# Which weight pieces are cast from fp32 in the third group of layer 0, and when the background casts of layer 1 run

**Profiler page.** The page is one execution under the profiler, slowest core; times in us unless marked ns, Lnnn a source line. Parts: engine busy times, 40 slices in busy tenths (PEclk is TensorE's granted clock), DMA queues, the critical chain, the costliest instruction groups (busy, mean ns, idle before and its releaser), DMA issues.

```text
span 2933.3 us, 50238 instructions; the slowest of 8 cores (2890.4 to 2933.3 us)
## 1 busy us (share of the span) xinstructions
PE 2770.5 (94%) x16034; PEld 1399.8 (48%) x16034; DVE 1587.0 (54%) x3578; ACT 1533.1 (52%) x3770; POOL 196.3 (7%) x336
## 2 busy tenths in 40 slices
PE   3778998989899999999999999999899999999997
PEld 1444544445454545545455545444454545454444
DVE  2435644646455555546555565556555655555544
ACT  2545534545354555545454655555554655555544
POOL 1000001100000000000000000000000000000000
PEclk9889999999999999999999999999999999999999
DMA  9598887564846546353625332443334242342446
GB/s 176 83 145 178 195 239 137 135 188 119 200 136 177 171 116 201 115 187 123 225 87 201 116 130 101 144 146 105 128 106 182 90 171 88 122 164 87 161 144 230
DMA packets 115641, 436.28 MB, mean 149 GB/s; under 512 B 18732, under 2 KB 45324, under 8 KB 80216
## 3 DMA queue, kind: packets, MB, share of 16 engines
q0 software_dynamic: 89024, 335.80, 41.8%
q1 hardware_dynamic: 26360, 97.28, 9.5%
HBM read 442.32 MB, written 79.22 MB: 178 GB/s over the span
## 4 chain that ended last, share of the span: by engine, by line
PE 86%; DMA 10%; DVE 2%; issue 1%; ACT 1%; POOL 0%; DVEq 0%; SPq 0%; ACTq 0%; POOLq 0%
PE ps_all L1146 29%; PE ps_all L1128 29%; PE ps_all L801 10%; PE ps_all L1070 8%; DMA s_wup<-w_up 2%; PE ps_all L1001 2%; PE ps_all L587 2%; PE ps_all L952 2%; DMA s_wout<-w_out 2%; DMA s_h<-x_p 1%; DMA h_mid<-s_h 1%; PE ps_all L1015 1%; DMA s_h<-h_mid 1%; PE ps_all L953 1%; PE ps_all L954 1%
## 5 line engine op out<-in xcount | busy, mean ns | idle before, releaser
L1146 PE MATMUL ps_all<-s_wdn,s_aT 128*128 128x512 bf16 x4288 | 1042.4, 382 | 15.4 <-ACT s_aT L1133 6.0
L1150 DVE TENSOR_TENSOR s_h<-s_h,ps_all 128x512 f32<-128x512 f32 x1072 | 735.4, 686 | 587.7 <-PE ps_all L1146 567.3
L1128 PE MATMUL ps_all<-s_xn2T,s_wup 128*128 128x512 bf16 (+2 forms) x4608 | 1018.7, 366 | 26.3 <-DMA s_wup<-w_up 17.2
L1128 PEld LDWEIGHTS ps_all<-s_xn2T,s_wup 128*128 128x128 bf16 x4608 | 446.7, 98 | 488.1 <-issue 40.1
L1132 ACT ACTIVATE s_relu<-ps_all 128x512 f32<-128x512 f32 (+2 forms) x576 | 326.3, 566 | 595.5 <-PE ps_all L1128 581.6
L1146 PEld LDWEIGHTS ps_all<-s_wdn,s_aT 128*128 128x128 bf16 x4288 | 407.6, 98 | 475.8 <-issue 53.8
L1133 ACT ACTIVATE s_aT<-s_relu 128x512 bf16<-128x512 f32 (+2 forms) x576 | 345.7, 600 | 42.0 <-PE ps_all L1146 5.7
L801 PE MATMUL ps_all<-s_win,s_xnT 128*128 128x512 bf16 (+1 forms) x1632 | 317.8, 347 | 17.7 <-DMA s_win<-w_in 13.3
L976 ACT ACTIVATE s_P<-ps_all,s_stat 128x256 bf16<-128x256 f32 x520 | 239.1, 475 | 61.6 <-DVE s_stat L966 61.6
L575 ACT ACTIVATE s_xhat<-s_h 128x1024 bf16<-128x1024 f32 x135 | 142.3, 1054 | 214.7 <-DVE s_h L1073 158.5
L1070 PE MATMUL ps_all<-s_wout,s_mixT 128*128 128x512 bf16 x1072 | 251.5, 383 | 2.5 <-ACT s_mixT L1020 2.5
(11 more groups left out here) (126 smaller groups left out, 1873.8 us busy)
## 6 DMA issues: line engine op xcount, KB each, us to landing
s_wup<-up_bf POOLq DMA_DIRECT2D x128, 1024.0 KB, 6.1
s_wdn<-dn_bf POOLq DMA_DIRECT2D x128, 1024.0 KB, 6.9
h_mid<-s_h SPq DMA_DIRECT2D x34, 512.0 KB, 8.3
s_h<-h_mid SPq DMA_DIRECT2D x34, 512.0 KB, 5.6
s_h<-x_p SPq DMA_DIRECT2D x32, 512.0 KB, 9.3
s_wup<-w_up POOLq DMA_DIRECT2D x16, 1024.0 KB, 17.0
s_wdn<-w_dn POOLq DMA_DIRECT2D x16, 1024.0 KB, 16.5
y_p<-s_h SPq DMA_DIRECT2D x32, 512.0 KB, 4.2
```

Source lines behind the costliest of these rows:

```text
L1128: r = e.matmul(ps_t[bk][:, 0:n], lhsT=wup_t[s][:, k, fc * 128:(fc + 1) * 128], rhs=x2[:, k, 0:n], start=(k == 0), stop=(k == 7))
L1146: r = e.matmul(ps_t[db][:], lhsT=aT[:, fc, j * 128:(j + 1) * 128], rhs=wdn_t[s][:, fc, hf * 512:(hf + 1) * 512], start=(fc == 0), stop=(fc ...
L1150: dve(lambda e, hf=hf, db=db: e.tensor_tensor(out=h_t[hs][:, hf * 512:(hf + 1) * 512], in0=h_t[hs][:, hf * 512:(hf + 1) * 512], in1=ps_t[d ...
```

**Old kernel.**

| | before |
|---|---|
| time, median of three runs (lowest, highest) | 2934.66 us (2930.7, 3368.12) |
| the profiled execution: its time, its span | 2935.18 us, 2933.3 us |
| spans of the eight cores | 2890.4 to 2933.3 us |
| TensorE (PE) busy, share of the span | 2770.5 us, 94% |
| VectorE (DVE), ScalarE (ACT), GpSimd (POOL) busy | 54%, 52%, 7% |
| chain that ended last | PE 86%, DMA 10%, DVE 2% |
| software_dynamic DMA queue (the one GpSimd issues to) | 335.80 MB, 41.8% of 16 engines' span |
| hardware_dynamic DMA queue (SyncE) | 97.28 MB, 9.5% |

**Task.**

```python
def _mlp(h, g, w_up, w_down):                 # w_up (1024, 4096), w_down (4096, 1024), fp32
    xn = _rmsnorm(h, g)
    a = jax.nn.relu(jnp.einsum('btd,df->btf', xn, w_up))
    return jnp.einsum('btf,fd->btd', a * a, w_down)

for l in range(DEPTH):                        # DEPTH = 2; prompt and sample tokens alike
    q, k, v, u = _project(hp, ln1[l], w_in[l])            # w_in (1024, 1280)
    a = _prompt_attention(_rope(q), _rope(k), v, attn_sinks[l])   # window of 128
    pm = _pool_mix(u, ...)                                # causal means over 2/4/8/16 rows
    hp = hp + jnp.einsum('bte,ed->btd', jnp.concatenate([a, pm], axis=-1), w_out[l])
    hp = hp + _mlp(hp, ln2[l], w_up[l], w_down[l])
```

**Change tried.** Whether a piece is cast from fp32 is now asked with its number `p`: in layer 0 even pieces are cast in groups 0 and 1, odd ones in groups 0, 1 and 2. Each is stored in the last group that casts it: even pieces in group 1, odd ones in group 2. So the 8 odd loads of group 2 (four of `w_up`, four of `w_down`) read fp32, and 8 of the 16 stores move from group 1 to group 2. The background casts of layer 1 begin with group 4 in place of group 2.

```diff
--- before.py
+++ after.py
@@ -513,6 +513,9 @@
 
     SEQ_M = [(l, m) for l in range(L) for m in range(len(MACROS[l]))]
 
+    def cast_piece(l, m, p):
+        return l == 0 and m < 2 + p % 2
+
     def load_up(gp):
         q, p = divmod(gp, NPIECE)
         if q >= len(SEQ_M):
@@ -520,9 +523,9 @@
         l, m = SEQ_M[q]
         s = gp % 2
         flat = wup_t[s][:].rearrange("p k n -> p (k n)")
-        if l == 0 and m < 2:
+        if cast_piece(l, m, p):
             dma("pool", wup_t[s][:], up_src(l, p), writes=[wup_b[s]], sembuf=wup_b[s])
-            if m == 1:
+            if m == 1 + p % 2:
                 dma("sp", up_d[l, p], flat, reads=[wup_b[s]], writes=[up_db[l][p]], sembuf=wst_b[0][s])
         else:
             dma("pool", flat, up_d[l, p], reads=[up_db[l][p]], writes=[wup_b[s]], sembuf=wup_b[s])
@@ -1164,7 +1167,7 @@
                     if p == NPIECE - 1:
                         finish(l, tiles[i])
             load_dn(q * NPIECE + p + 2)
-            if l == 0 and m >= 2 and p % 2 == 1:
+            if l == 0 and m >= 4 and p % 2 == 1:
                 convert_next()
 
     def finish(l, ti):
```

**Outcome.** Faster: a run takes 0.56% less time than it did.

| | before | after |
|---|---|---|
| median of three runs (lowest, highest) | 2932.01 us (2930.7, 2934.66) | 2914.91 us (2912.49, 2918.97) |
| ratio to before, 95% interval | | 0.9944 [0.9923, 0.9966] |
| the profiled execution: its time, its span | 2935.18 us, 2933.3 us | 2918.97 us, 2917.3 us |
| spans of the eight cores | 2890.4 to 2933.3 us | 2874.2 to 2917.3 us |
| TensorE busy | 2770.5 us | 2769.0 us |

What follows compares the result with a forecast made beforehand. TensorE was taken to bound the kernel, so only its idle time could be won or lost. The terms -2 + 3 - 5 = -4 us gave 2930 us, between 2912 and 2948 us.

Steps and rivals of the forecast that it cites:

- 2 us of the 9.9 idle: Group 1, 225 to 300 us: losing 8 of 16 stores lands its cast loads earlier, winning 2 us of TensorE's 9.9 idle.
- +3 us for late pieces: Group 2: 8 cast loads of 17.0 us still mostly hide within about 21 us a piece; 3 us allowed for lateness.
- about half, 5 us less: Groups 2 and 3: without the w_in cast just before it, the sample tile's 10.1 us key cache wait falls 5 us.
- costs about nothing: Groups 7 and 8: they get background casts instead, but DMA engines run half idle there, so about no cost.
- The way to the other side: Group 2: 8 cast loads each 10.9 us late, 87 us at full exposure, giving 3017 us; slower by over 2%: 0.03.

**Why the prediction came out right in direction and too small in size.**

Forecast were 2930 us, a gain of 4 us, in a range from 2912 to 2948 us; measured were 2914.9 us, a gain of 16.4 us, just inside the lower end. The sign and the idea were right: TensorE's waits for transfers in groups 1 to 3 got shorter. A quarter of the gain was forecast, and the near hit of one term (the key cache, below) was luck.

Three words are used below. The lead at a group is how much earlier than in the kernel before the first finished tile of that group is stored, as the mean of the eight cores in one profiled execution. The change of pieces is that the odd weight pieces are cast and stored in group 2. The new order is the order of TensorE, VectorE and ScalarE instructions that the list scheduler chose when it was fed with the new transfers; runs held one of the two orders fixed by a list.

**The main cause of the gain is that the background casts of layer 1 left groups 2 and 3, and the scheduler's new order of compute instructions is a second, smaller cause.** With the casts moved alone, in the old compute order, the kernel took 0.9963 [0.9927, 1.0] of the time before, and its lead of 10.4 us arose in groups 2 to 4. With the new order alone it took 0.997 [0.9938, 1.0003], with a lead of 2.7 us at group 6. The times of these two are too close together to rank them; the leads along the kernel do. With the change of pieces alone it took 1.0036 [0.9994, 1.0077] and lay 20 us behind at group 6. Moved casts and new order together, with the pieces as before, took 0.9961 [0.9917, 1.0005]. The mean of the eight cores' spans, over all runs of a kernel, is steadier than the slowest core:

| what differs from the kernel before | runs | mean span, us | same for the kernel before, us (runs) | difference |
|---|---|---|---|---|
| new compute order alone | 8 | 2910.2 | 2914.6 (14) | -4.4 |
| casts moved alone | 9 | 2908.5 | 2914.6 (14) | -6.1 |
| all transfers changed, old order | 2 | 2907.1 | 2914.6 (14) | -7.5 |
| pieces alone | 7 | 2929.5 | 2914.6 (14) | +14.9 |
| casts moved, new order | 5 | 2902.7 | 2912.6 (10) | -9.9 |
| the whole change | 3 | 2898.3 | 2911.7 (1) | -13.4 |

Single runs of the kernel before scatter by 4 us (standard deviation) in this measure. Casts and order add up to most of the gain; neither alone is more than half of it here. What was wrong in the forecast were the sizes of the sum, term by term.

- **Group 1, "2 us of the 9.9 idle".** With 8 of its 16 stores gone, the group ended 3.8 us further ahead, and 3.5 us with the change of pieces alone. The term was put at half its size.
- **Group 2, cast loads, "+3 us for late pieces".** Late pieces cost next to nothing, but the cast loads did cost, by way of other transfers. The forecast took 17.0 us for a cast load, a median over the first groups, where the DMA engines were at a share of 0.86 (225 to 300 us). With the background casts gone the cast loads of group 2 landed in 10.9 and 9.9 us, and TensorE's waits for them from 400 to 760 us came to 0.2 us a core. With the background casts left in they took 17.5 and 15.1 us, and even then TensorE waited only 1.5 us for them on the slowest core. Yet in the old order the kernel with the casts moved alone gained 5.8 us in group 2, and the one with the pieces changed as well 0.5 us; TensorE's waits from 400 to 760 us were 9.6 us a core in the first and 12.7 in the second, of which 5.0 and 7.9 were for the norm of a new tile (`s_xhat`). So the term was about right in size, in that order, with another wait behind it. In the new order these waits are 7.8 us a core with the casts moved alone and 8.2 us with the whole change. Each of these is one execution.
- **The key cache, "about half, 5 us less".** All of it went, 4.4 us on the mean of the cores (10.1 on the slowest, from which the forecast was made). The size came out near by luck, by two errors against each other. The new order alone took this wait from 4.4 to 2.0 us a core, the moved casts alone to nothing.
- **Groups 3 and 4, not in the sum.** With the order, below, this is what the sum lacked most. The prediction said that casts leave "groups 2 and 3", but priced only the one wait of 10.1 us near the cast of `w_in`. The lead grew by 3.8 us in group 3 and by 3.6 us in group 4; with the casts moved alone by 1.0 and 3.4 us, with all transfers changed in the old order by 2.7 and 4.5. Before, the last cast of groups 2 and 3 is issued as the next group begins (at 601.6 and 781.8 us), when finished tiles are stored and new ones loaded into their buffers; in the chain of waits at the end of group 2 three such transfers lasted 39.5 us, and 34.1 us after. From 740 to 930 us TensorE's waits for `s_xhat` fell from 2.6 us a core to 0.7 us, and with the casts moved alone to 0.7 us too, while the new order alone left them at 2.7. From 400 to 760 us they fell from 6.1 to 2.7 us, but that is mostly the order's: with the casts moved alone they were 5.0 us, with the new order alone 1.9.
- **Groups 7 and 8, "costs about nothing".** They gave back 5.3 us. All four kernels with casts in those groups lost 5.3 to 6.7 us there, and the kernels whose casts stayed in groups 2 to 6 lost none. TensorE's waits from 1230 to 1570 us rose from 0.1 to 4.3 us a core. A DMA share of half had been read as room. But the tile loads of layer 1 begin there (`s_h<-h_mid`), and on core 7 between 1240 and 1440 us their median rose from 5.9 to 11.5 us.
- **The clock, not in the sum.** From 450 to 525 us the granted clock of the slowest core rose from 0.93 to 1.00 as the idle time fell from 10.1 to 1.8 us. TensorE's waits of all kinds from 400 to 760 us fell by 15.0 - 8.2 = 6.8 us a core, and the lead grew by 7.9 us from group 1 to group 3. With the change of pieces alone they rose by 34.3 - 15.0 = 19.3 us, and the kernel fell back by 22.9 us, at a granted clock of 0.93 from 400 to 570 us where it was 0.96.
- **The order, not in the sum.** The prediction took it that the change acts only on transfers, but the list scheduler answered with another order of the compute instructions. With all the new transfers but the old compute order, the lead was 12.5 us at group 6 in place of 17.0, and the median time 2922.6 us in place of 2914.9. So some 4 to 8 us of the 16.4 hang on the scheduler's new order; the two runs of that kernel give this no interval.
- **The way to the other side**, 8 cast loads late by 10.9 us each, did not come. Its near relative did when the background casts were left in: the kernel lost 22.9 us in groups 2 and 3, not through late weight pieces but through tiles and the key cache.

What the wrong terms on transfers have in common is that a load's own lateness was priced, and not what it does to others. The GpSimd queue's casts slow the SyncE queue's tile transfers. The Trainium skill, "DMA: Bandwidth & Descriptors", section "SWDGE vs HWDGE vs iDMA", says that the two kinds of queue feed the same 16 DMA engines, each of which alternates between them. The trace agrees in that the queues hinder each other: with six background casts a group on the GpSimd queue in place of four, the median tile store on the SyncE queue took 7.7 to 20.3 us on the eight cores in place of 3.6 to 4.8 (920 to 1250 us, one execution each). That it is by alternation no run here shows.

Open is whether the change of pieces gives anything now that the casts are out of its way. Moved casts with the new order, without it, reached 2913.2 to 2914.3 us in three of five runs, as fast as the whole change (2914.9). In the other two, at 2933.8 and 2937.7 us, the cores of one die were as fast as in these three, so a part worth more than a few us is unlikely, but not shown to be nothing.

**What to carry to other kernels.**

Price a background transfer by what it does to the transfers that the compute engines wait for, above all the chain "store a buffer, load into it, normalise", and look at where in time each is issued: here the ends of groups were hurt, though the casts were programmed inside them. Spreading matters as much as placing: four casts a group cost nothing that is seen in the quiet groups 5 and 6, and with six a group the kernel lost more than the whole change had brought (1.0044 of the time before, against 0.9944). Where a scheduler orders the instructions, hold its order fixed before a gain is put down to the data's movement: here the order alone had a part.

**What the runs showed of the hardware that was not expected.**

- A mean DMA share of half does not say that there is room. On core 1 from 900 to 1240 us, TensorE of the kernel before was busy for 339.8 of 340 us at a DMA share of 0.55 and 161 GB/s; with six background casts a group in place of four it was idle for 25 us, at a share of 0.58 and 153 GB/s.
- A 1 MB load with a cast took 9.9 to 10.9 us in group 2 without background casts, and 15.1 to 17.5 us when they shared the queue; a 128 KB load took 4.0 and 18.0 us in the same two cases, so the small transfer suffers most in proportion.
